# Reordering of the turn copies, U's evacuations, a side sum and a gate low, and a last gate worked over two tiles at a time

## The edit

In the middle: the copies of `turn0` and `turn1` stand ahead of the first GATES evacuations and not behind the second, that of `turn2` stays there; the scalings of v are cut into 8 and 4 with one evacuation of U between; GpSimd's last side sum waits until v is scaled; half a low part of a gate chunk goes ahead of a multiplication on VectorE. At the end: the matrix product of `norm3` stands one tile later in TensorE's list; VectorE handles six of the eight tiles of the last gate in pairs; ScalarE's sigmoids, squares and gains stand in another order, with six gains behind the root of the final norm; and the first half of y waits for four gains only.

```diff
--- before.py
+++ after.py
@@ -94,7 +94,7 @@
 
 AUX_AT = {"v_mean": 31, "v_var": 36, "turn0": 42, "turn1": 42, "turn2": 43,
           "mix0": 44, "mix1": 45, "mix2": 47, "mix3": 48, "c_mean": 49, "c_var": 56,
-          "norm2": FIRST["F1"] + 3, "norm3": FIRST["G"] + 2}
+          "norm2": FIRST["F1"] + 3, "norm3": FIRST["G"] + 3}
 
 ROOTS = {name: n for n, name in enumerate(["norm1", "v_var", "c_var", "norm2", "norm3", "norm4"])}
 
@@ -809,6 +809,14 @@
                     act.wait_ge(window_copied, 2)
                     act.dma_start(io["window"], window_rows).then_inc(glu_stored, 16)
 
+            def scale_v(tiles):
+                for k in tiles:
+                    act.activation(vn[:, k, :], vt[:, k, :], ACT.Identity, scale=col(LNV_G, k), bias=col(LNV_B, k)).then_inc(vn_done, 1)
+
+            def copy_turned(g):
+                wait_aux(act, f"turn{g}")
+                act.activation(v_tok[:, g * 512:(g + 1) * 512], aux_bank(f"turn{g}"), ACT.Copy).then_inc(v_turned, 1)
+
             def beside(j):
 
                 if j == V_SQUARE_AT:
@@ -818,12 +826,11 @@
                     root("v_var")
                 if j == VN_AT:
                     act.wait_ge(v_scaled, 1)
-                    for k in range(KB):
-                        act.activation(vn[:, k, :], vt[:, k, :], ACT.Identity, scale=col(LNV_G, k), bias=col(LNV_B, k)).then_inc(vn_done, 1)
+                    scale_v(range(VN_FIRST))
+                if j == VN_AT + 1:
+                    scale_v(range(VN_FIRST, KB))
                 if j == TURN_AT:
-                    for g in range(3):
-                        wait_aux(act, f"turn{g}")
-                        act.activation(v_tok[:, g * 512:(g + 1) * 512], aux_bank(f"turn{g}"), ACT.Copy).then_inc(v_turned, 1)
+                    copy_turned(2)
                 q = j - GB_HIGH_AT
                 if 0 <= q < 4:
                     act.wait_ge(gb_done, q + 1)
@@ -837,6 +844,8 @@
                 evacuate("U", i, u[:, i, :], ACT.Gelu_apprx_tanh, col(B_U, i), u_done)
                 beside(FIRST["U"] + i)
                 side_products(4)
+            copy_turned(0)
+            copy_turned(1)
             act.wait_ge(side_added, SIDE_SUMS * len(SIDE_TILES))
             for i in range(2 * KD):
                 j = FIRST["GATES"] + i
@@ -907,20 +916,28 @@
                 act.wait_ge(x3_done, i + 1)
                 act.activation(x3_gained[:, i, :], x3[:, i, :], ACT.Copy, scale=col(G_FIN, i)).then_inc(xf_done, 1)
 
-            for i in range(KD):
+            def sigmoid(i):
                 act.wait_ge(z_done, i + 1)
                 act.activation(z[:, i, :], z[:, i, :], ACT.Sigmoid, bias=col(B_PLE, i)).then_inc(g_done, 1)
-                if i == KD - 1:
-                    act.activation(spare[:, 1:2], eps[:, 0:1], ACT.Sqrt)
-                if i:
-                    if i - 1 < KD - LATE_SQUARES:
-                        act.wait_ge(x3_done, i)
-                        act.activation(sq[:, i - 1, 0:N], x3[:, i - 1, :], ACT.Square).then_inc(sq4_done, 1)
-                    if i < KD - 1:
-                        gain(i - 1)
+
+            def square(i):
+                act.wait_ge(x3_done, i + 1)
+                act.activation(sq[:, i, 0:N], x3[:, i, :], ACT.Square).then_inc(sq4_done, 1)
+
+            for i in range(4):
+                sigmoid(i)
+            for i in range(2):
+                square(i)
+                gain(i)
+            for i in range(4, KD - 1):
+                sigmoid(i)
+            for i in range(2, KD - LATE_SQUARES):
+                square(i)
+            sigmoid(KD - 1)
+            act.activation(spare[:, 1:2], eps[:, 0:1], ACT.Sqrt)
             root("norm4")
-            gain(KD - 2)
-            gain(KD - 1)
+            for i in range(2, KD):
+                gain(i)
             act.wait_ge(y_done, 2)
             act.dma_start(io["y"][:, KD // 2:, :], y[:, KD // 2:, :]).then_inc(y_stored, 16)
 
@@ -945,6 +962,8 @@
                     pool.wait_ge(side_added, step - 1)
                 pool.tensor_tensor(sums[:, 0:count, :], sums[:, 0:count, :], row[:, 0:count, :], ALU.add).then_inc(side_added, 1)
                 if group == SIDE_GROUPS - 1:
+                    if n == len(SIDE_TILES) - 1:
+                        pool.wait_ge(v_scaled, 1)
                     pool.wait_ge(side_added, step)
                     pool.tensor_tensor(sums[:, 0:4, :], sums[:, 0:4, :], sums[:, 4:8, :], ALU.add).then_inc(side_added, 1)
                     pool.wait_ge(side_added, step + 1)
@@ -1196,6 +1215,8 @@
                 dve.tensor_tensor(gb[:, 3 * q:3 * q + 3:2, 0:CHUNK], parts[:, 0:4:3, :], bs_p[:, 2 * q:2 * q + 2, :], ALU.add).then_inc(mixed, 1)
                 for g, rows in enumerate((slice(0, P // 2), slice(P // 2, P))):
                     dve.tensor_tensor(gb[rows, 3 * q + 1, 0:CHUNK], parts[rows, 1 + g, :], bs_p[rows, 2 * q + g, :], ALU.add).then_inc(mixed, 1)
+                if q == 2:
+                    low_half(N_EARLY + 2, 0)
                 dve.wait_ge(mixed, 1 + 3 * (q + 1))
                 tiles = slice(3 * q, 3 * q + 3)
                 dve.tensor_tensor(gb[:, tiles, :], gb[:, tiles, :], u[:, tiles, :], ALU.mult).then_inc(gb_done, 1)
@@ -1207,7 +1228,6 @@
                     gates_sum(GATES_TILES[0])
                 if q == 2:
                     gates_sum(GATES_TILES[1])
-                    low_half(N_EARLY + 2, 0)
                     low_half(N_EARLY + 2, 1)
                     gates_sum(GATES_TILES[2])
                     gates_sum(GATES_TILES[3])
@@ -1337,46 +1357,60 @@
             inverse("norm3")
 
 
+            def gate_pair(p):
+                j, tiles = FIRST["G"] + 2 * p, slice(2 * p, 2 * p + 2)
+                done(j + 1)
+                banks = acc[:, bank_of(use_of(j)):bank_of(use_of(j)) + 2, 0:2 * N]
+                if p in G_SPLIT:
+                    rows = two_rows(halves, p)
+                    dve.tensor_reduce(rows, banks.rearrange("p b (s t) -> p b t s", s=2), AX_X, ALU.add).then_inc(g_summed, 1)
+                    dve.wait_ge(g_summed, p - G_SPLIT[0] + 1)
+                    dve.scalar_tensor_tensor(out=z[:, tiles, :], in0=rows, scalar=DOWN, in1=over_tiles(rstd[:, 0:N], 2),
+                                             op0=ALU.mult, op1=ALU.mult).then_inc(z_done, 2)
+                else:
+                    dve.tensor_tensor(z[:, tiles, :], banks[:, :, 0:N], over_tiles(rstd[:, 0:N], 2), ALU.mult).then_inc(z_done, 2)
+
             def gate_input(i):
                 j = FIRST["G"] + i
                 done(j)
-                if i // 2 in G_SPLIT:
-                    row = halves[:, i % 4, :]
-                    dve.tensor_reduce(row, bank(j, 2 * N).rearrange("p (s t) -> p t s", s=2), AX_X, ALU.add).then_inc(g_summed, 1)
-                    dve.wait_ge(g_summed, i - 2 * G_SPLIT[0] + 1)
-                    dve.scalar_tensor_tensor(out=z[:, i, :], in0=row, scalar=DOWN, in1=rstd[:, 0:N], op0=ALU.mult, op1=ALU.mult).then_inc(z_done, 1)
-                else:
-                    dve.tensor_tensor(z[:, i, :], bank(j), rstd[:, 0:N], ALU.mult).then_inc(z_done, 1)
-
-            def add_embedding(i):
-                dve.wait_ge(g_done, i + 1)
+                dve.tensor_tensor(z[:, i, :], bank(j), rstd[:, 0:N], ALU.mult).then_inc(z_done, 1)
+
+            def add_embedding(i, count):
+                tiles = slice(i, i + count)
+                dve.wait_ge(g_done, i + count)
                 dve.wait_ge(pe_done, i // 2 + 1)
-                dve.tensor_tensor(t_pe[:, i, :], z[:, i, :], pe_out[:, i, :], ALU.mult).then_inc(t_done, 1)
-                dve.wait_ge(t_done, i + 1)
-                dve.tensor_tensor(x3[:, i, :], x2[:, i, :], t_pe[:, i, :], ALU.add).then_inc(x3_done, 1)
+                dve.tensor_tensor(t_pe[:, tiles, :], z[:, tiles, :], pe_out[:, tiles, :], ALU.mult).then_inc(t_done, count)
+                dve.wait_ge(t_done, i + count)
+                dve.tensor_tensor(x3[:, tiles, :], x2[:, tiles, :], t_pe[:, tiles, :], ALU.add).then_inc(x3_done, count)
 
             dve.wait_ge(v_stored, 16)
-            gate_input(0)
-            for i in range(1, KD):
-                gate_input(i)
-                add_embedding(i - 1)
+            gate_pair(0)
+            gate_pair(1)
+            add_embedding(0, 2)
+            gate_pair(2)
+            add_embedding(2, 2)
+            gate_input(KD - 2)
+            add_embedding(4, 2)
+            gate_input(KD - 1)
+            add_embedding(KD - 2, 1)
 
             def late_square(i):
                 dve.wait_ge(x3_done, i + 1)
                 dve.tensor_tensor(sq[:, i, 0:N], x3[:, i, :], x3[:, i, :], ALU.mult).then_inc(sq4_late_done, 1)
 
-            add_embedding(KD - 1)
+            add_embedding(KD - 1, 1)
             late_square(KD - 1)
             inverse("norm4")
-            dve.wait_ge(xf_done, KD)
             half_k = KD // 2
             for n in range(2):
                 k = n * half_k
```

(2 more changed lines are left out.)

## The program it belongs to

```python
h = _rmsnorm(x, g_mix); z = h @ w_in + b_in          # A: lin, gate; B: u, v; branch gates
glu = a_lin * jax.nn.sigmoid(a_gate)
ya = depthwise_causal_conv(glu, conv_w, conv_b)      # 31 taps
ya = jax.nn.silu(_layernorm(ya, ln_a_g, ln_a_b)) @ w_a_out
u, v = gelu(zb) split;  v = _layernorm(v, ln_v_g, ln_v_b)
yb = (u * _chunk_spatial_mix(v, w_s, b_s)) @ w_b_out # 8 groups of 128x128 position mixing
m = jax.nn.sigmoid(g_a) * ya + jax.nn.sigmoid(g_b) * yb
x = x + m @ w_o
x = x + jnp.square(jax.nn.relu(_rmsnorm(x, g_ffn) @ w_ff1)) @ w_ff2
gate = jax.nn.sigmoid(_rmsnorm(x, g_ple) @ w_ple_gate + b_ple_gate)
x = x + gate * (p_l @ w_ple)
return _rmsnorm(x, g_final)
```

## Where the time went without the edit

| | |
|---|---|
| time, median of 2 runs | 293.78 us (291.77 to 295.8) |
| profiled execution, its own time | 293.68 us |
| its span (slowest core, core 6) | 291.9 us |
| spans of the 8 cores | 287.5 to 291.9 us |
| busy share: TensorE, VectorE, ScalarE, GpSimd | 96%, 87%, 71%, 35% |
| moved by DMA | 87.16 MB, mean 299 GB/s |
| chain that ended last, largest shares | DMA 38%, VectorE 36%, TensorE 11% |

### Profiler output for the unedited kernel

One profiled execution on the slowest core, in us unless ns is written; L12 is line 12 of the kernel. 1 busy time (PEld: TensorE's weight loads), 2 busy tenths in 40 slices (PEclk: granted clock), 3 DMA queues, 4 the chain that ended last, 5 costly groups with the idle time before them and its releaser, 6 DMA issues.

```text
span 291.9 us, 6733 instructions; the slowest of 8 cores (287.5 to 291.9 us)
## 1 busy us (share of the span) xinstructions
PE 280.2 (96%) x2646; PEld 273.5 (94%) x2646; DVE 253.9 (87%) x507; ACT 208.0 (71%) x415; POOL 101.0 (35%) x116
## 2 busy tenths in 40 slices
PE   8999999999999999999997999999999999999792
PEld 8999999998999999999996999999999999999791
DVE  1568999999999799999559979999999999886894
ACT  3465789996979654995167794867778786785583
POOL 1084556975590032001135561262626101112000
PEclk9999999999999999999999999999999999999998
DMA  6999999999999999999999999999999999996001
GB/s 166 310 320 319 341 336 328 314 226 354 313 329 324 348 323 346 327 320 336 333 335 340 336 329 295 304 341 335 333 329 342 330 341 338 339 328 250 11 0 74
DMA packets 13711, 87.16 MB, mean 299 GB/s; under 512 B 1648, under 2 KB 2416, under 8 KB 3824
## 3 DMA queue, kind: packets, MB, share of 16 engines
q1 hardware_dynamic: 12528, 84.84, 87.5%
q10 hardware_dynamic: 1152, 1.89, 2.4%
HBM read 85.13 MB, written 1.60 MB: 297 GB/s over the span
## 4 chain that ended last, share of the span: by engine, by line
DMA 38%; DVE 36%; PE 11%; issue 6%; ACT 6%; POOL 1%; DVEq 0%; POOLq 0%; ACTq 0%
DMA weights_ring<-weights_in 38%; DVE w_lo L1098 21%; PE acc L529 6%; ACT w_hi L731 4%; PE aux L617 3%; DVE halves L1303 3%; DVE relu L1308 2%; PE acc L554 1%; DVE f L1177 1%; DVE sq L1028 1%; DVE gb L1201 1%; DVE gb L1177 1%; DVE w_lo_extra L1098 1%; DVE gb L1198 1%; DVE rstd L1046 1%
## 5 line engine op out<-in xcount | busy, mean ns | idle before, releaser
L1098 DVE SCALAR_TENSOR_TENSOR w_lo<-weights_ring,w_hi 128x1024 f16<-128x1024 f32 x94 | 115.8, 1268 | 10.8 <-ACT w_hi L731 10.8
L731 ACT ACTIVATE w_hi<-weights_ring 128x1024 fp32r<-128x1024 f32 x94 | 94.1, 1047 | 20.3 <-DMA weights_ring<-weights_in 19.3
L529 PE MATMUL acc<-h,weights_ring 128*128 128x132 f32 (+1 forms) x576 | 67.8, 277 | 0.6 <-DMA weights_ring<-weights_in 0.6
L529 PEld LDWEIGHTS acc<-h,weights_ring 128*128 128x128 f32 x576 | 66.5, 189 | 1.0 <-issue 1.0
L1090 DVE SCALAR_TENSOR_TENSOR acc<-glu,pt,acc 128x128 f32<-128x128 f32 x145 | 38.4, 343 | 0.0
L554 PE MATMUL acc<-f_hl,w_hi 128*128 128x264 f32 x256 | 35.2, 290 | 0.1
L554 PE MATMUL acc<-xg_hl,w_hi 128*128 128x264 f32 x224 | 33.9, 293 | 0.0
L554 PEld LDWEIGHTS acc<-f_hl,w_hi 128*128 128x128 f32 x256 | 32.1, 189 | 0.3 <-POOL f_hl L990 0.3
L990 POOL TENSOR_TENSOR f_hl<-f,f_hl 128x264 fp32r<-128x264 f32 x16 | 20.6, 1291 | 32.7 <-ACT f L893 32.7
L554 PEld LDWEIGHTS acc<-xg_hl,w_hi 128*128 128x128 f32 x224 | 28.9, 189 | 0.0
L761 ACT ACTIVATE prod<-glu,pt 128x128 f32<-128x128 f32 x90 | 28.8, 396 | 0.0
(11 more groups left out here) (159 smaller groups left out, 447.7 us busy)
## 6 DMA issues: line engine op xcount, KB each, us to landing
weights_ring<-weights_in SPq DMA_DIRECT2D x77, 1024.0 KB, 19.4
weights_ring<-first_tiles_in SPq DMA_DIRECT2D x4, 512.0 KB, 9.1
v_out<-v_kept SPq DMA_DIRECT2D x1, 792.0 KB, 21.5
x<-x_in SPq DMA_DIRECT2D x2, 324.0 KB, 5.6
wm<-ws_t_in ACTq DMA_DIRECT2D x1, 512.0 KB, 9.8
bs_p<-bs_p_in ACTq DMA_DIRECT2D x1, 512.0 KB, 19.8
y_out<-m SPq DMA_DIRECT2D x1, 264.0 KB, 2.3
y_out<-m ACTq DMA_DIRECT2D x1, 264.0 KB, 2.4
```

The costliest lines, as they stand in the source:

```text
L529: last = pe.matmul(bank(j, n), w, operand(k), start=k == 0, stop=k == depth - 1)
L731: act.activation(high, raw, ACT.Copy, scale=UP).then_inc(w_hi_done, 1)
L1098: dve.scalar_tensor_tensor(out=lower, in0=raw, scalar=UP, in1=high.bitcast(F32), op0=ALU.mult, op1=ALU.subtract).then_inc(w_lo_done, 1)
```

## Forecast, written ahead of the run

The weight stream was taken to bound the middle (counted zero), the work after it the end. There 1.1 us earlier less 0.4 us given back made 0.7, with a little from the middle 0.8: 293.0 us, range 291.0 to 294.9.

## On the chip

Run time went down by 0.83%.

| | before | after |
|---|---|---|
| time, median | 293.26 us (16 runs) | 290.84 us (17 runs) |
| ratio, 95% interval | | 0.9917 [0.9888, 0.9946] |
| profiled execution, its own time | 293.68 us | 290.68 us |
| its span (slowest core) | 291.9 us (core 6) | 288.9 us (core 0) |
| spans of the 8 cores | 287.5 to 291.9 us | 286.0 to 288.9 us |

The change took 2.4 us off the time (0.8%, between 0.5 and 1.1%).

What follows compares the result with a forecast made beforehand.

Steps and rivals of the forecast that it cites:

- The term for the middle: Turn copies, U, side sum and gate low: counted as zero, with a little allowed that raised 0.7 us to 0.8.
- the term for the end: Work after the weight stream: last square and root about 1.1 us earlier, 0.4 us given back, 0.7 us off.
- The middle is bound by the weight stream, so its gain is waited away: Between 100 and 113 us DMA is busy 0.99 at 333 GB/s; savings vanish before the next chunk lands, counted zero.
- Of the middle's work, 1 to 2 us are saved on TensorE: In the middle, the reordering of turn copies, U, side sum and gate low saves TensorE or ScalarE 1 to 2 us.
- VectorE paces the last gate, and the last square comes 1.1 us earlier: Last gate: nine merged operations save VectorE 1.6 us, ScalarE holds part back; last square and root about 1.1 us earlier.
- The norm3 stall of 1.49 us is not on the path, since the reciprocal stays where it is: Last gate: moving norm3's product removes a 1.49 us TensorE idle, but the reciprocal stays and VectorE paces from there.
- Six gains behind the root give 0.4 us back: End of y: six gains instead of two, about 2.1 us ahead of y's second half, cost 0.4 us.
- The queue runs dry and the time ends at 294.8 us: Middle: later side sum and gate low hold back slots or first B products; DMA queue dry 1 to 2 us.

## Looking back

### Why the prediction was wrong

The prediction was 0.8 us off the time, with next to nothing for the middle; measured were 2.4 us. The direction was right. The term for the middle was wrong, and so was its reason; the term for the end (0.7 us; it came to 1.37) was too small, with one of its steps wrong.

**Main cause of the outcome.** The gain has two sources of about the same size: TensorE comes through the middle sooner, which brings G's start forward by 1.43 us between the two slowest cores (1.29 us in the mean of eight), and the last gate is shorter, by 1.37 us between the two slowest cores (20.62 to 19.25 us from G's start to the end of y). The second source gives more than 0.1 us only on late cores, those whose last weights land shortly ahead of G's start or behind it, and the slowest core of the kernel before is one: there ScalarE took the last but one chunk that it splits in work 2.1 us ahead of G's start, on an on-time core of the same execution 4.0 us ahead. On a chip whose weights came in time, the middle alone took 0.85 us off and the end alone 0.1 us; with the stream made later by a transfer of 0.5 MB, the end alone took 1.95 us off, up to 1.5 us of which was a fall of TensorE's clock that the two traces of the result do not show. What either part alone gives on a chip like that of the result has not been measured, so there the split rests on the two traces.

**"The middle is bound by the weight stream, so its gain is waited away": this step failed.** Instead, 1.29 of the 1.53 us by which B starts earlier were still there at G, in the mean of the cores. The step took a DMA share of 0.99 and a long transfer in the chain as proof of a bound. A full queue shows that transfers are outstanding, not that anybody is waiting for them. TensorE's waits in the kernel before, over the whole run, say who waited (engine, line, what for: us in total, times, longest us):

```profile
PE acc L554 <- POOL m_hl L990: 1.9, 2, 1.1
PE aux L588 <- DVE total L1041: 1.5, 1, 1.5
PE aux L617 <- POOL ones_b L932: 1.2, 1, 1.2
PE acc L529 <- DMA weights_ring<-weights_in: 0.6, 2, 0.3
PE aux L601 <- ACT v_tok L826: 0.5, 1, 0.5
```

Directly for weights it waited 0.6 us out of 292. The first line is an indirect wait, and it goes back to the very transfer that the prediction named, which landed at 148.07 us (127.17 + 20.90): ScalarE waited 3.99 us for it, VectorE 2.16 us for ScalarE, with the sum that TensorE needs next standing behind that in its list, and GpSimd and TensorE waited in turn at the start of stage O. The lines of this core, from the timelines of ScalarE, VectorE and TensorE:

```profile
148.16 2.00 ACT L731 ACTIVATE w_hi<-weights_ring 128x1024 fp32r<-128x1024 f32 x2 [3.99 <-DMA weights_ring<-weights_in]
149.25 1.23 DVE L1098 SCALAR_TENSOR_TENSOR w_lo<-weights_ring,w_hi 128x1024 f16<-128x1024 f32 x1 [2.16 <-ACT w_hi L731]
157.33 0.39 PE L554 MATMUL acc<-m_hl,w_hi 128*128 128x264 f32 x1 [0.86 <-POOL m_hl L990]
159.20 0.39 PE L554 MATMUL acc<-m_hl,w_hi 128*128 128x264 f32 x1 [1.05 <-POOL m_hl L990]
```

So on the slowest core the stream did hold TensorE for 1.9 us between B and G. Two other cores of that execution had 1.06 us of this wait, five had none, and after the change three had it again (1.92, 1.48 and 0.73 us): it takes back a part of the gain on some cores, not the whole on all. Where the weights were in time nothing was taken back. With 14 products added to TensorE's middle, some 3.1 us of work, the median core took 3.1 us longer, and B to G took 146.03 to 146.05 us with these products, with the end alone and with the middle alone, though B began up to 4 us apart. So with the weights in time a stall of TensorE in the middle costs its full length. With the stream delayed by 0.5 MB it is open how much of the middle's gain is left: by the median time none of it, by the median span of the cores all of it, and the runs scatter by more than this gain. The Trainium skill ("HBM Reference", section "Specifications (TRN2)") gives about 358 GB/s as the effective share of a core when both of a pair stream. The traces agree roughly: of the 96 stretches of 20 us between 20 and 260 us on the eight cores of the kernel before, 75 show 329 to 340 GB/s, the others 302 to 328. The DMA share alone cannot tell whether TensorE waits for a stream that is so close to its share: it is 0.99 to 1.00 on cores that waited in stage O and on cores that did not.

**"Of the middle's work, 1 to 2 us are saved on TensorE": this held.** B starts 1.53 us earlier in the mean of the cores (0.88 us on the chip whose weights came in time); 1.02 us of that is the distance of the first transposes to the third (3.69 to 2.67 us), where TensorE waited for ScalarE, mostly for turn copies that stood behind two gate evacuations.

**"VectorE paces the last gate, and the last square comes 1.1 us earlier": too small on the slowest core, and only half of the mechanism.** From norm3's reciprocal to the last square it was 9.75 us before (275.70 to 285.45) and 8.27 us after (274.25 to 282.52): 1.48 us. An operation on a pair took 0.43 us, as estimated (0.42), but eleven operations were merged, not nine: two reductions, 0.43 us for one tile and 0.70 for a pair, were left out of the count. What the estimate set against the saving for ScalarE was not there: the squares of tiles 2 to 5 run in one stretch ahead of the last sigmoid, the table load followed the last sigmoid at once, and VectorE has no wait in this stretch.

**"The norm3 stall of 1.49 us is not on the path, since the reciprocal stays where it is": this step failed too.** The reciprocal did stay (7.24 and 7.22 us behind G's start). But in the kernel before TensorE's last tile is not ready ahead of VectorE, which waits 0.20 us for it (core 6):

```profile
283.88 0.30 DVE L1349 TENSOR_TENSOR xa<-acc,rstd 128x132 f32<-128x132 f32 x1 [0.20 <-PE acc L529]
```

From the start of norm3's product to the end of that tile TensorE takes 10.1 us on all eight cores before, stalled or not, and 8.5 us after, where one tile less stands behind the product. With the product put back and the rest of the change kept it was 10.1 us again, VectorE waited 0.87 and 0.45 us for tiles, and from the reciprocal to the last square it took 9.70 us: the pairs alone took 0.05 us off this stretch, where the whole change took 1.48 us off it on the slowest core. That run had its chunks in time. On a late core the stall holds the product back (5.31 us behind G's start instead of 3.72), and by these distances the same 10.1 us would follow it; neither the pairs alone nor the new place alone was run there. With the chunks in time the whole change moves the product from 3.72 to 5.11 us behind G's start, so that 0.1 us is left of the gain.

**"Six gains behind the root give 0.4 us back": too much.** From the last reciprocal to the end of y it took 2.34 us before and 2.47 us after: 0.13 us. The six gains took 1.87 us rather than 2.1, and their first part lies beside the reciprocal of 0.98 us and the first half of y.

**"The queue runs dry and the time ends at 294.8 us", the way to the other side: did not happen.** Between 113 and 130 us the DMA share of the eight cores was 0.97 to 1.00 before and 0.97 to 0.99 after.

**What the forecast could not see.** All the lines that it was worked out from came from the slowest core, a late one. There the stream was not over when the last gate began, as the prediction had it: the last chunk landed at 271.09 us, 2.6 us behind G's start. On the on-time cores of the same execution G to y took 19.03 us and norm3 did not wait. The time is that of the slowest core, so the late ones are those that count, but the sum was given as one number for a kernel with two regimes.

### What to carry to other kernels

A DMA share of 1.00 is no bound by itself: look in the waits of the compute engine for what it waits for, and follow each wait back through the other engines, as a late transfer can show as a wait for GpSimd. In a doubtful case add a few microseconds of work to the compute engine: here 3.1 us of it cost 3.1 us. When the time is that of the slowest of several cores, compare two cores of one execution before reading rows off the slowest one: here they differed by up to 2.2 us behind the same instruction. A reordering that gives 0.1 us on a core with its data in time gave 1.4 us on one whose data come late. And before an operation's stall is called off the path, compare how far the two engines are apart at the end of the stretch: here it was 0.20 us, and speeding up VectorE alone took 0.05 us off the stretch.

### What the runs showed of the hardware

The same kernel before took 289.24 us on one chip, 292.2 us on another and 293.26 us in the runs of the result, with granted clocks of 0.98 or more wherever they are on record, so a gain of 0.8% has to be compared on one chip. The landing of the same stream differs as well: in one execution of it the last chunk landed between 266.81 us (core 2) and 271.09 us (core 6).

After TensorE had waited 1.04, 0.62 and 1.69 us, in the kernel before with a transfer of 0.5 MB added, its granted clock fell to the lower level (1.2 GHz) for a few microseconds, which cost 1.5 us. After the one wait of 1.69 us ahead of norm3's product, in the kernel before itself (core 1), it stayed at 1.00.

VectorE and GpSimd slowed each other, and the one that started second paid. The timeline before (first fence), where the sum of 128x512 starts while VectorE scales v, and after (second fence), where it waits for the end of that scaling:

```profile
76.56 7.09 POOL L946 TENSOR_TENSOR prod<-prod 128x1024 f32<-128x1024 f32 x3 [3.10 <-DVE total L1041]
...
82.83 2.49 DVE L1148 TENSOR_TENSOR vt<-vt,rstd 128x1584 f32<-128x1584 f32 x1
...
83.74 2.71 POOL L949 TENSOR_TENSOR prod<-prod 128x512 f32<-128x512 f32 x1
```

```profile
75.66 7.10 POOL L963 TENSOR_TENSOR prod<-prod 128x1024 f32<-128x1024 f32 x3 [3.09 <-DVE total L1060]
...
81.93 2.49 DVE L1167 TENSOR_TENSOR vt<-vt,rstd 128x1584 f32<-128x1584 f32 x1
...
84.50 1.28 POOL L968 TENSOR_TENSOR prod<-prod 128x512 f32<-128x512 f32 x1 [1.74 <-DVE vt L1167]
```

The sum of 128x512 took 2.71 us, ending 1.13 us behind the product, and 1.28 us alone. VectorE's product takes 2.49 us in both kernels, but in both it starts while the last sum of 128x1024 still runs, for another 0.8 us. In the run with the middle alone it found GpSimd idle on the four cores whose TensorE was slower, and there it took 1.81 us (core 2):

```profile
91.11 1.81 DVE L1159 TENSOR_TENSOR vt<-vt,rstd 128x1584 f32<-128x1584 f32 x1
```

So the wait that the change put ahead of the sum took nothing off VectorE: what VectorE pays for is the sum ahead of it. The Trainium skill ("SBUF — State Buffer", section "SBUF: two separate sides") says of the port pair that VectorE and GpSimd share that it is an exclusive lock, held for a whole instruction by whichever started first, where VectorE reads two operands from SBUF and GpSimd reads SBUF too. The trace agrees to within 0.2 us: a product that waited for the sum ahead of it would take 0.8 and 1.81 us, and took 2.49; a sum that waited for the rest of the product would take 1.6 and 1.28 us, and took 2.71.
